# Tying each piece of a transposing load to a feed-forward group of its own

## The diff under test

The 16 loads are no longer inserted into the list of feed-forward units. Load number c - 3 is put into the plan right behind the up projection and product of column group c of block 1, for c = 3 to 18, and its issue on SyncE waits for that up projection (`fu`, c, 1), beside the waits that it had. Size, number, source and destination of the loads are as they were.

```diff
 ROWS = BLK + 8
+FIRST_LD = 3
...
             self.group("fu", k, c, b)
             self.release(x)
             self.emit(("ff", k, c, b))
+            if b == 1 and FIRST_LD <= c < FIRST_LD + 2 * KC and k % NSPAN < NSPAN - 1:
+                self.load_chunk(k + 1, (c - FIRST_LD) // KC, (c - FIRST_LD) % KC)
...
-        ffn = self.ffn_units(k)
-        if k % NSPAN < NSPAN - 1:
-            for i in range(2 * KC):
-                ffn.insert(8 + 6 * i, (0.0, lambda i=i: self.load_chunk(k + 1, i // KC, i % KC)))
-        out += ffn
+        out += self.ffn_units(k)
...
                     if k:
                         sp_.wait_ge(*full(("pb", k - 1, KC - 1, b)))
+                        if kind == "ld_c":
+                            sp_.wait_ge(*full(("fu", k - 1, FIRST_LD + b * KC + c0, 1)))
```

## The program it belongs to

```python
hn = rmsnorm(h, g_mix)
u, c_q, c_kv, k_rope, gate_a, gate_b = split(hn @ w_in)
a = pool_mixer(u)                                  # trailing windows of 2, 4, 8, 16
b = mla_attention(q, k, v)                         # 16 heads, causal
merged = sigmoid(gate_a) * (a @ w_pa) + sigmoid(gate_b) * (b @ w_pb)
h = h + merged @ w_o
hn = rmsnorm(h, g_ffn)
h = h + (silu(hn @ w_gate) * (hn @ w_up)) @ w_down # d_ff = 2816
```

## Baseline

| | |
|---|---|
| median of 3 runs | 4437.28 us (4417.8 to 4741.15) |
| profiled execution's own time | 4439.47 us |
| span of its slowest core (core 1) | 4437.6 us |
| spans of the other cores | 4393.4 to 4418.2 us |
| PE, share of the span | 96% |
| ACT, DVE, POOL | 51%, 43%, 14% |
| chain that ended last | PE 88%, DVE 3%, DMA 3%, ACT 3%, issue 3% |
| packets under 512 B | 161632 of 243548 |
| queue of the weights (software_dynamic) | 349.47 MB, 46.9% of 16 engines' span |
| queue of SyncE (hardware_dynamic) | 181.19 MB, 15.0% of 16 engines' span |
| `sb_bx<-bS` DMA_TRANSPOSE | x144, median 5.2 us from issue to landing |
| `sb_wb<-wst`, 1024 KB | x182, median 8.8 us from issue to landing |

### Profiler output for the unedited kernel

One profiled execution on the slowest core, in us unless ns is written; L12 is line 12 of the kernel. 1 busy time (PEld: TensorE's weight loads), 2 busy tenths in 40 slices (PEclk: granted clock), 3 DMA queues, 4 the chain that ended last, 5 costly groups with the idle time before them and its releaser, 6 DMA issues.

```text
span 4437.6 us, 106597 instructions; the slowest of 8 cores (4393.4 to 4437.6 us)
## 1 busy us (share of the span) xinstructions
PE 4262.8 (96%) x37176; PEld 2828.6 (64%) x37176; DVE 1919.1 (43%) x4093; ACT 2250.1 (51%) x4907; POOL 605.1 (14%) x1582
## 2 busy tenths in 40 slices
PE   7899999998999999999999999999999999999998
PEld 3566666665666666666666666666666666666665
DVE  6744444253353434344254344334434434344443
ACT  6866755463464655455465465455455453122221
POOL 0122211110111111111111121111111110010000
PEclk9999999999999999999999999999999999999999
DMA  6355576667655746565565565665664578687775
GB/s 163 107 127 110 122 152 102 115 157 93 136 135 100 156 81 110 108 149 103 104 146 94 99 152 89 119 133 96 111 140 81 95 148 105 125 173 112 148 139 107
DMA packets 243548, 537.48 MB, mean 121 GB/s; under 512 B 161632, under 2 KB 161632, under 8 KB 213088
## 3 DMA queue, kind: packets, MB, share of 16 engines
q0 software_dynamic: 64416, 349.47, 46.9%
q1 hardware_dynamic: 178624, 181.19, 15.0%
HBM read 767.73 MB, written 82.41 MB: 192 GB/s over the span
## 4 chain that ended last, share of the span: by engine, by line
PE 88%; DVE 3%; DMA 3%; ACT 3%; issue 3%; POOL 0%; SPq 0%; DVEq 0%; ACTq 0%; POOLq 0%
PE ps L1129 71%; PE ps L1181 10%; PE ps L1208 5%; DMA sb_wb<-wst 2%; ACT sb_pt L1319 1%; PE ps L1201 1%; ACT L1319 1%; PE ps L1174 1%; PE ps L1160 1%; DVE sb_act L1440 1%; DMA sb_hn<-gS 0%; DVE sb_nx L1440 0%; DVE sb_h L1440 0%; DVE sb_hn L1440 0%; DVE sb_qh L1437 0%
## 5 line engine op out<-in xcount | busy, mean ns | idle before, releaser
L1129 PE MATMUL ps<-sb_hn,sb_wb 128*128 128x344 bf16 (+1 forms) x11712 | 1888.0, 310 | 52.2 <-issue 27.6
L1319 ACT ACTIVATE sb_pt<-ps 128x512 bf16<-128x512 f32 (+4 forms) x2624 | 1290.5, 533 | 808.1 <-PE ps L1181 775.0
L1129 PEld LDWEIGHTS ps<-sb_hn,sb_wb 128*128 128x128 bf16 x11712 | 1138.3, 98 | 637.1 <-issue 69.3
L1129 PE MATMUL ps<-sb_act,sb_wb 128*128 128x344 bf16 (+1 forms) x6720 | 1068.7, 310 | 23.3 <-DVE sb_act L1440 15.7
L1129 PEld LDWEIGHTS ps<-sb_act,sb_wb 128*128 128x128 bf16 x6720 | 655.0, 98 | 361.0 <-issue 35.5
L1181 PE MATMUL ps<-sb_qh,sb_kh 128*128 128x512 bf16 (+3 forms) x2560 | 847.2, 348 | 28.0 <-ACT sb_pt L1319 18.0
L1208 PEld LDWEIGHTS ps<-sb_vh,sb_pt 128*128 128x128 bf16 x8704 | 545.8, 98 | 226.3 <-issue 7.7
L1208 PE MATMUL ps<-sb_vh,sb_pt 128*128 128x65 bf16 x8704 | 665.8, 193 | 3.0 <-issue 1.7
L1704 POOL TENSOR_SCALAR_AFFINE_SELECT sb_pt<-sb_pt 128x128 bf16<-128x128 bf16 (+1 forms) x1088 | 338.8, 321 | 1962.9 <-ACT sb_pt L1319 1954.2
L1319 ACT ACTIVATE sb_sg<-ps 128x344 f32<-128x344 f32 (+1 forms) x576 | 263.4, 458 | 589.7 <-PE ps L1129 581.9
L1440 DVE SCALAR_TENSOR_TENSOR sb_sg<-sb_sg,ps 128x344 f32<-128x344 f32 (+1 forms) x528 | 269.3, 510 | 640.2 <-ACT sb_sg L1319 640.0
(11 more groups left out here) (93 smaller groups left out, 2351.4 us busy)
## 6 DMA issues: line engine op xcount, KB each, us to landing
sb_wb<-wst POOLq DMA_DIRECT2D x182, 1024.0 KB, 8.8
sb_wb<-wst POOLq DMA_DIRECT2D x96, 704.0 KB, 7.4
sb_wb<-wst POOLq DMA_DIRECT2D x72, 768.0 KB, 8.8
sb_h<-xB SPq DMA_DIRECT2D x21, 1376.0 KB, 8.5
hS<-sb_h SPq DMA_DIRECT2D x12, 1376.0 KB, 11.8
sb_h<-hS SPq DMA_DIRECT2D x12, 1376.0 KB, 8.5
bS<-sb_bp SPq DMA_DIRECT2D x128, 128.0 KB, 3.8
outB<-sb_h SPq DMA_DIRECT2D x10, 1376.0 KB, 12.5
```

Source lines behind the costliest of these rows:

```text
L1129: ins = pe.do.matmul(o, a, c, start=i == 0, stop=i == len(pairs) - 1)
L1319: return act.do.activation(out=o, in_=i, func=f, **kw)
```

## Measured

The kernel now needs 1.6% more time.

| | before | after |
|---|---|---|
| runs compared, us | 4417.8, 4437.28 | 4470.6, 4498.9, 4522.47 |
| ratio to before | 1 | 1.0158, 95% interval 1.0109 to 1.0207 |
| profiled execution, slowest core | 4437.6 us | 4468.0 us |
| other cores of it | 4393.4 to 4418.2 us | 4427.5 to 4460.9 us |

A forecast was written before the change was run, and what follows sets the result against it. TensorE was taken to bound the kernel, so only its gaps could be won. Of 38 us lost in holes, 20 to 25 would return: 4437 - 20, about 4417 us, range 4398 to 4440 us.

The forecast's parts named there:

- What bounds the kernel: Whole kernel: TensorE sets the end, busy for 96% of the span; only its gaps, about 175 us, can be won.
- Bursts of transposing loads make holes: Loads of bx for the next span: bursts leave TensorE holes, 38 us on this core; spacing returns 20 to 25 us.
- each burst is followed by a hole: TensorE after SyncE's bursts: windows from 3760 and 3990 us lose 14 and 7 us, a third place some 17 us.
- The third hole: From 1030 us on, TensorE works 3.8 us out of 20; some 17 us lost, not certain to recur in each execution.
- That spaced loads pass the weight loads without harm: Spaced loads: four feed-forward groups apart, about 4.6 us, 16 take about 74 us; same transposes and bytes move.
- The other side: Spread loads meet eight or nine weight tiles, not three or four: 3 us at each of 8 spans, plus stores; 4455 us.
- Attention stores held back behind the new waits: SyncE's queue: stores behind the waits should lose little; their delay was counted, unsized, in the slower case of 4455 us.
- The slowest core: Other cores already end 19 to 44 us earlier, so a run's slowest core wins less than the summed 38 us.

## Afterwards

### Why the prediction was wrong

The main cause: the new wait put half of the transposing loads on the very event that lets a weight load go, and where the two are issued together (0.47 us apart in the trace) both can stretch, the transposing loads from a median of 6 us to one of up to 33 us and the weight loads from 8.5 to 30 us. TensorE then waits for weights, on the slowest core of the change 11 times and 48.1 us in all. With only those eight of the sixteen loads of a span moved off that event, by half a column group of the feed-forward (2.3 us), the kernel ran at 0.9963 (0.9948 to 0.9978) of the time before; with only those eight left on it, and the other eight moved, the mean span of a core was 4448.9 us, as with the whole change (4447.9), against 4409 to 4413 us before.

- **What bounds the kernel: right.** TensorE is busy for 95 to 97% in every run, and only its gaps moved.
- **Bursts of transposing loads make holes, and spacing them gives 20 to 25 us back on the slowest core: right, but not for this change.** With all loads waiting for block 0 of their group (half a group earlier), spaced as wide, the time was 0.9954 (0.9936 to 0.9971) of before, which is 20 us of 4437. The forecast of 4417 us is what the change would have brought half a group earlier: the median there was 4413.5 us. In the two stretches of 200 us in which the last three spans load and TensorE runs dense work alone (the lone stretches), its loss fell from 8.8 to 0.4 us a core. That each burst is followed by a hole was read on one core and is too strong: in the same execution four of the 16 bursts of the lone stretches left none. The third hole that was counted, 17 us from 1030 us on, was on that core alone; with all loads half a group earlier no core had one there.
- **That spaced loads pass the weight loads without harm: this is the step that failed.** It took the spacing (four matmul groups, about 4.6 us) for all that counts, and did not ask what else is issued when the chosen group ends. The buffer of every weight tile of the gate and up projections, two column groups each, is freed by the odd group on block 1, so the code of the wait and the code of the weights' order, side by side, would have shown that every second wait is on that event. In place of a gain, TensorE was idle for 30.0 us a core in the two lone stretches, where it had been for 8.8. Counted in matmuls, which has the lower clock after a hole in it, the eight cores together fell short of the undisturbed 1400 and 1370 by 2147 where it had been 674; at 200 us / 1400 each that is an estimated 38 us a core against 12, or 26 of the 35 us by which the mean span grew.
- **The other side was priced too low.** It was put at 4455 us, with 3 us for each of eight spans, from loads meeting more weight tiles, and left outside the range. The sum does not close either: 8 x 3 us on 4437 us is 4461 us before any attention store. Merely meeting them costs nothing: with all loads half a group earlier, one is issued each 4.6 us and lands in 6.2 us, so each weight load has them in flight beside it, and no time was lost. Nearly all of the loss came in two of the eight spans, at 26 us a core together. With the new wait taken from these two alone, the ratio was 1.0019 (0.9985 to 1.0054).
- **Attention stores held back behind the new waits: no part in it that can be measured.** That kernel kept the wait in all spans under attention, and its mean span was within 4 us of the kernel before (4416.7 against 4413.0 us).
- **The slowest core.** The prediction took off a little, since not every core has every hole. That cuts the other way as well: the stretching hits some cores and not others, and the time is that of the unluckiest. Core 1 of the change's profiled execution had no hole in the lone stretches and core 4 lost 35 us in the first one; a mean growth of 35 us became some 70 us (1.58% of 4437) for the slowest of eight.

Two rules of the Trainium skill bear on this. The page "DMA: Bandwidth & Descriptors", section "Rules for kernel authors", says that DMAs issued from different engines run on the same 16 DMA engines and interleave; the trace agrees, as stretched transposing loads (33.0 us) and stretched weight loads (30.1 us) come together, with the engines' share at up to 1.38. The page "Advanced Engine Details and Errata", section "X-Bar Transpose (TRN2)", says that transposing DMAs are as fast as regular ones. Here a plain copy of as many bytes landed in 3.9 us, the transposing loads off the event in 6.2 us, and in 33.0 us on the worst core with half of them on it, so for these loads beside a stream of weights the measurement decides against it. The copy had fewer and larger packets, so this holds for the two loads as they are and not for the transposing alone.

What stays open is why being issued together matters. A weight load is in flight nearly all the time (8.5 us out of 9.12), so overlap alone is not it. Nor does the coincidence always strike: in the change's profiled execution core 1 issued its first spaced load at 3775.01 us and a weight load at 3775.48, the same 0.47 us apart, and lost nothing. Under attention the same waits do harm more seldom, but they do: in the first span that loads so, on two of eight cores, the transposing loads took a median of 26.3 and 20.5 us and the weight loads 22.4 and 19.9 us, and TensorE was busy for 184.4 and 188.2 us of the 200 from 950 us on, where the other six had 193.6 to 197.9; with all loads half a group earlier all eight had 195.38 or more. Why it is seldom there was not tried; the DMA engines are less loaded, with a share of 0.59 on core 4 between 1200 and 3640 us, against 0.71 from 3700 to 3900 us before the change and 1.03 after it.

### What to carry to other kernels

When a load is tied to a step of the compute, look up what else waits for that step: everything that waits for the same event is issued at once. Spread transposing loads, but put them between the events on which the large loads go; here half a column group, 2.3 us, was the difference between 1.6% slower and 0.5% faster. Look at all cores: a stretching that strikes by chance shows on one core and not on its neighbour, and the kernel pays for the worst.

### What the runs showed of the hardware

- The same 16 transposing loads beside the same weight loads, in the same program, took a median of 6.1 us to landing on one core (0.026 us a packet of their queue) and 33.0 us on another (0.26 us a packet), with medians of 11.8 to 30.0 us on others. Where they stretch, all queues together move less: 79 GB/s in the 120 us from 3740 us, against 125.
- A plain copy of the same 88 KB, in rows of 704 bytes and on the same events, took a median of 3.7 to 4.7 us in all 16 lone spans and stretched in none.
